# Other places for a head's loads, output transposes and gate in a differential attention stage

## What was changed

Three things move, and no instruction is added or removed. First, in SyncE's order, load_gate of a head moves from the end of its even batch to the middle of its odd batch, between the first value pages and key page 8, where load_maps of the next head stood; load_maps moves to the even batch, behind its last key page. Second, the transposes of a head's outputs move from tile 5 (blocks 1 to 3) and tile 7 (block 1) of the next head to tile 3 (blocks 3 to 5) and tile 4 (block 1), with the root and the scaling in tile 2 in place of 4 and the store at tile 6 in place of 8; the pieces of the samples take the slots that are freed. Third, ScalarE takes the gate's tanh in tiles 11 to 14 in place of 12 to 15, while VectorE's product with the gate stays in tiles 12 to 15.

```diff
--- before.py
+++ after.py
@@ -912,7 +912,7 @@
         par = lambda t: t // NT % 2
         width = lambda t: max(blocks(t), blocks(t - 2) + 2)
         V_AT = {(NT * h + 2 + g // 2, 1 + g % 2): (h, g) for h in range(HEADS) for g in range(4)}
-        O_AT = {(NT * h + NT + 5 + g // 3 * 2, 1 + g % 3): (h, g) for h in range(HEADS - 1) for g in range(4)}
+        O_AT = {(NT * h + 19 + g // 3, 3 + g if g < 3 else 1): (h, g) for h in range(HEADS - 1) for g in range(4)}
         BESIDE = [(t, j) for t in range(NTILE + 2) for j in range(1, width(t)) if (t, j) not in V_AT and (t, j) not in O_AT]
         STRIDE, LONG = 24, 31
         assert STRIDE * (NSEQ - 1) + LONG <= len(BESIDE)
@@ -1001,16 +1001,14 @@
                 h = b // 2
                 keys_sync(sp, l, b, range(KS, 8))
                 values_sync(sp, l, b, (0, 1))
-                if b % 2 and h + 1 < HEADS:
-                    load_maps(h + 1)
+                if b % 2:
+                    load_gate(h)
                 keys_sync(sp, l, b, range(8, NP))
-                if b % 2 and h + 1 < HEADS:
-                    load_values(h + 1)
+                if h + 1 < HEADS:
+                    load_values(h + 1) if b % 2 else load_maps(h + 1)
                 if b + 1 < NSEQ:
                     keys_sync(sp, l, b + 1, range(KS))
                 values_sync(sp, l, b, (2, 3))
-                if b % 2 == 0:
-                    load_gate(h)
 
         def beside_scalar(act, b, k):
             if K_AT <= k < K_AT + NP:
@@ -1176,17 +1174,17 @@
                 act.dma_start(MT[bass.ds(RW + h * P, P), 0:SEQ], cg[:, :]).then_inc(c_sto, 16)
             for t in range(NTILE + 2):
                 h, s_ = t // NT, t % NT
-                if h and s_ == 8 and t < NTILE:
+                if h and s_ == 6 and t < NTILE:
                     store_head(h - 1)
                 for j in range(width(t)):
                     if j < 2 and 1 <= t <= NTILE:
                         exp(t - 1, j)
                     if j < blocks(t - 2):
                         copy_turned(t - 2, j)
-                    if j == 0 and h and s_ == 4:
+                    if j == 0 and h and s_ == 2:
                         head_root(h - 1)
-                    if j == 0 and 12 <= s_:
-                        gate_tanh(h, s_ - 12)
+                    if j == 0 and 11 <= s_ < 15:
+                        gate_tanh(h, s_ - 11)
                     if (t, j + 1) in V_AT:
                         vh, vg = V_AT[t, j + 1]
                         t_full(act, "v", vh, vg)
@@ -1302,7 +1300,7 @@
                     beside(t, j)
                 if h and s_ == 1:
                     head_sums(h - 1)
-                if h and s_ == 4:
+                if h and s_ == 2:
                     head_scaled(h - 1)
             dve.wait_ge(o_kept, NSEQ)
             dve.tensor_tensor(osq_s[:, :, :], O_s[:, :, :], O_s[:, :, :], ALU.mult).then_inc(so_sq, 1)
```

## The computation

```python
# shapes: q, k (B, T, 4 heads, 2 maps, 64), v (B, T, 4 heads, 128)
def diff_attend(q, k, v, q_pos, k_pos, lam):
    s = jnp.einsum('bqhcd,bkhcd->bhcqk', q, k) / math.sqrt(DIFF_HEAD_DIM)
    s = jnp.where(k_pos[None, :] <= q_pos[:, None], s, -jnp.inf)
    p = jax.nn.softmax(s, axis=-1)
    attn = p[:, :, 0] - lam * p[:, :, 1]
    return jnp.einsum('bhqk,bkhe->bqhe', attn, v)

def diff_sample(q, k, v, lam, k_pool, v_pool, page_table):
    k_past = k_pool[page_table].reshape(B, -1, DIFF_HEADS, 2, DIFF_HEAD_DIM)
    v_past = v_pool[page_table].reshape(B, -1, DIFF_HEADS, DIFF_V_DIM)
    k_all = jnp.concatenate([k_past, k], axis=1)
    v_all = jnp.concatenate([v_past, v], axis=1)
    return diff_attend(q, k_all, v_all, past + jnp.arange(T), jnp.arange(past + T), lam)

# in mixer_layer
    o = attend(q, k, v, lam)
    o = rms_norm(o, subln_w, SUBLN_EPS) * (1.0 - lam_init)
    diff_out = o.reshape(B, T, DIFF_WIDTH) * jax.nn.silu(diff_gate)
```

## Baseline

| | us |
|---|---|
| time, median of 3 runs | 4932.4 |
| lowest and highest | 4929.44, 4934.56 |
| profiled execution's own time | 4932.4 |
| its span in the trace | 4930.6 |
| TensorE busy (matmuls) | 4087.3 (83%) |
| VectorE busy | 2024.3 (41%) |
| ScalarE busy | 1751.1 (36%) |
| mean granted clock of TensorE | 0.918 |

### Profiler output for the unedited kernel

How to read it: one execution, slowest core, us unless ns; L and a number is a source line. 1 busy time by engine, 2 the same in 40 slices (tenths; PEclk the granted TensorE clock), 3 DMA queues, 4 the chain that set the end, 5 groups by cost and what they waited for, 6 DMA issues and landing times.

```text
span 4930.6 us, 114295 instructions
## 1 busy us (share of the span) xinstructions
PE 4087.3 (83%) x49138; PEld 3555.5 (72%) x49138; DVE 2024.3 (41%) x4536; ACT 1751.1 (36%) x3584; POOL 481.9 (10%) x264
## 2 busy tenths in 40 slices
PE   3999998788877788867989999968888687888495
PEld 2999998677764555546989999957777455555395
DVE  4111111666645555542231111146666455555335
ACT  3000000666655565541110000036666455566111
POOL 1222221000000000001032222200000000000200
PEclk9999999799998899987989999979999899999597
DMA  4211111111104343333221121111110244353333
GB/s 161 78 74 70 69 74 61 38 43 39 39 25 146 120 161 128 95 132 121 87 80 69 67 76 65 65 61 33 42 40 27 86 146 133 96 161 97 113 119 132
DMA packets 227651, 427.63 MB, mean 87 GB/s; under 512 B 32162, under 2 KB 137636, under 8 KB 212900
## 3 DMA queue, kind: packets, MB, share of 16 engines
q1 hardware_dynamic: 213316, 339.18, 21.6%
q10 hardware_dynamic: 13824, 81.07, 4.0%
HBM read 304.91 MB, written 123.80 MB: 87 GB/s over the span
## 4 chain that ended last, share of the span: by engine, by line
PE 66%; DVE 12%; ACT 8%; issue 5%; SPq 4%; DMA 4%; POOL 1%; ACTq 0%; DVEq 0%
PE psum L1859 10%; PE psum L1860 10%; PE psum L1861 10%; PE psum L1336 4%; PE psum L1364 3%; PE psum L699 3%; PE psum L1510 3%; PE psum L1512 2%; PE psum L1511 2%; PE psum L1106 2%; PE psum L1352 2%; PE psum L696 2%; ACT arena L1146 2%; SPq L965 1%; DMA arena<-in_cache_k 1%
## 5 line engine op out<-in xcount | busy, mean ns | idle before, releaser
L1859 PE MATMUL psum<-x_hi,w_parts 128*128 128x416 f32 x2640 | 931.8, 353 | 57.4 <-POOL w_parts L1817 57.4
L1860 PE MATMUL psum<-x_lo,w_parts 128*128 128x416 f32 x2640 | 927.8, 351 | 0.0
L1861 PE MATMUL psum<-x_hi,w_parts 128*128 128x416 f32 x2640 | 927.2, 351 | 0.0
L1826 DVE TENSOR_TENSOR arena<-psum,arena 128x416 f32<-128x416 f32 x330 | 195.5, 592 | 1281.4 <-PE psum L1861 1281.1
L318 ACT ACTIVATE arena<-arena 128x256 f32<-128x256 f32 x16 | 8.2, 514 | 1541.6 <-DVE arena L442 1541.6
L1859 PEld LDWEIGHTS psum<-x_hi,w_parts 128*128 128x128 f32 x2640 | 497.1, 188 | 65.3 <-POOL w_parts L1817 60.8
L1243 DVE TENSOR_SCALAR_CACHE_REDUCE arena<-psum 128x512 f32<-128x512 f32 (+3 forms) x640 | 357.5, 607 | 356.0 <-PE psum L1336 219.6
L1861 PEld LDWEIGHTS psum<-x_hi,w_parts 128*128 128x128 f32 x2640 | 497.5, 188 | 6.6
L1860 PEld LDWEIGHTS psum<-x_lo,w_parts 128*128 128x128 f32 x2640 | 498.5, 189 | 4.4
L1336 PE MATMUL psum<-arena 64*128 64x512 f32 (+3 forms) x1280 | 327.1, 615 | 58.7 <-DMA arena<-out_proj_t 36.7
L1364 PE MATMUL psum<-arena 128*128 128x128 f32 x2176 | 315.1, 287 | 64.1 <-ACT arena L1155 46.8
(11 more groups left out here) (339 smaller groups left out, 6855.3 us busy)
## 6 DMA issues: line engine op xcount, KB each, us to landing
out_proj_t<-arena ACTq DMA_DIRECT2D x66, 1040.5 KB, 4.2
arena<-in_cache_k SPq DMA_DIRECT2D x256, 256.0 KB, 2.8
arena<-in_cache_v SPq DMA_DIRECT2D x256, 256.0 KB, 3.0
arena<-in_w_in SPq DMA_DIRECT2D x66, 512.0 KB, 3.5
arena<-out_proj_t SPq DMA_DIRECT2D x32, 1024.0 KB, 6.4
arena<-out_proj_t SPq DMA_DIRECT2D x96, 257.0 KB, 3.1
m_raw<-mixed_t SPq DMA_DIRECT2D x10, 1664.0 KB, 7.2
x_res<-x_cur SPq DMA_DIRECT2D x10, 1664.0 KB, 18.3
```

The source lines that it names most:

```text
L1826: dve.tensor_tensor(ost[:, b % 2, 1 + g * TG:1 + (g + 1) * TG], bank[q % 8][:, 0:TG], RSTD[:, cols(g)], ALU.mult).then_inc(p_ev, 1)
L1859: pe.matmul(bank[q % 8][:, 0:TG], w_hi[:, b % 3, k, :], x_hi[:, k, cols(g)], start=(k == 0), stop=False)
L1860: pe.matmul(bank[q % 8][:, 0:TG], w_hi[:, b % 3, k, :], x_lo[:, k, cols(g)], start=False, stop=False)
L1861: mm = pe.matmul(bank[q % 8][:, 0:TG], w_lo[:, b % 3, k, :], x_hi[:, k, cols(g)], start=False, stop=(k == KT - 1))
```

## Measured

New time over old: 1.0074, so slower.

The changed kernel takes 4978.1 us (median of 6 runs, 4958.5 to 4985.6), the kernel before 4938.2 us beside it (6 runs, 4929.4 to 4952.6). The ratio is 1.0074, with a 95% interval of 1.0049 to 1.0097: slower by about 37 us, where 16 us faster was forecast. The profiled execution took 4979.6 us.

A forecast was written before the change was run, and what follows sets the result against it. In prompt and sample attention TensorE carries most of the chain and waits for late key pages. Loads gain 10 us a layer, 20 in both, less 4 us for other effects: 4932 - 16 = 4916 us, between 4898 and 4934.

The forecast's parts named there:

- the earlier tanh: ScalarE's tanh in attention: can wait a little for VectorE's gate product; within 4 us taken off with other things.
- The gain from the loads: Key-page waits in attention: 4.4 us less in each of heads 0 to 2, about 3 us lost in head 3; net 20.
- The outputs and the root: Output transposes and root moved to tiles 3, 4 and 2: work unchanged, root still between two long exponentials; within the 4 us.
- The other side: Root delays value copies, output transposes lack scores: 3 us in six heads, gate load no gain; about 4945 us; slower 0.08.

## Afterwards

### Why the prediction was wrong

**The main cause.** The forecast was 16 us faster, 4916 us; the changed kernel takes 4978.1 us against 4938.2 before. The change moves the gate's load later, behind eight value pages that take SyncE about 8 us to issue, and at the same time lets ScalarE take the gate's tanh one tile earlier. In head 0 ScalarE comes to the tanh at 1606.98 us, the load is issued at 1610.05, and the tanh starts at 1615.60. That wait occurs in all eight heads, 77.5 us in all on ScalarE, and TensorE's waits for a bank that ScalarE should have emptied come to 69.3 us, against 2.1 us with the tanh put back. With the tanh put back by one tile the kernel takes 4944.7 us in place of 4978.1, although TensorE's waits for the late key page then come back, 41.4 us in place of 1.7; with the tanh left in its new tile 11 and the gate's load issued before the value pages it takes 4908.0 us. So neither the early tanh nor the load's new place costs this by itself: the cost is the pair of them.

**The step that failed.** The prediction said of the earlier tanh only that it could wait a little for VectorE's gate product, and put 4 us beside it together with other things. It never asked when the gate lands against when the tanh wants it. The trace before had both: the value pages were issued from 1591.91 to 1600.30 and the maps, whose place the gate takes, at 1600.51; with 5 to 6 us for 1 MB (an estimate, half of the 10.9 us from the maps' issue to the page's landing behind them) the gate lands at about 1606. The changed kernel bears the estimate out: 5.55 us from the gate's issue to the tanh. ScalarE comes to the new place of the tanh, behind the first copy of tile 11 (L1155), when that copy ends at 1597.41, and starts the tanh in its old place, tile 12 (L1172), at 1618.11. ScalarE of the kernel before in time:

```profile
1596.81 0.60 ACT L1155 ACTIVATE arena<-psum 128x512 f32<-128x512 f32 x1 [0.57 <-PE psum L1352]
...
1618.11 0.62 ACT L1172 ACTIVATE arena<-arena 128x512 f32<-128x512 f32 x1
```

So the old place was safe and the new one was some 8.6 us too early, which is what the changed kernel shows in head 0 (8.62 us). This one term was worth 32 to 33 us, measured twice, with the outputs in the old place and in the new one.

**The gain from the loads: right direction, too large.** The forecast was that TensorE waits 4.4 us less for the key page in each of heads 0 to 2 and 3 us more in head 3, net 20 us over both layers. In the kernel with the loads alone the waits of heads 0 to 2 fell from 47.3 to 29.8 us over both layers, 2.9 us a head, and head 3 rose from 3.2 to 10.5 us, 3.7 us a head: net 10 us of waits. For its 4.4 us the prediction took the 10.9 us from the maps' issue to the page's landing nearly in proportion to their 2.25 MB, though a part of them does not shrink with the load ahead: a key page with nothing large ahead of it lands 2.8 us after its issue in the median. In head 0 of the kernel with the loads alone the gate is issued at 1599.92 and the page's transposes start at 1608.09: 8.2 us in place of 10.9, for 1 MB less. During the wait before, the DMA engines moved 332 GB/s, at which 1 MB takes about 3.2 us (an estimate), nearer to the 2.7 us measured.

The time fell by 4 us (ratio 0.9989, interval 0.9975 to 1.0002, so no change is not excluded). Why that is less than the 10 us of waits stays open, and so does the gain's true size. The profiled execution, the fastest of the ten at 4912.4 us, has attention phases that are 18.0 us shorter than before, close to the forecast, with 10 us less of busy time of TensorE; the others took 4920.6 to 4935.7 us. The granted clock goes with this: 0.921 over the fastest execution, 0.915 over the slowest.

The clock also has a part behind each wait. The stretches that follow have their length and each engine's busy time, and granted clock, DMA share and GB/s as the last three columns. First the kernel before in head 0's wait of 8.71 us, then the kernel with the loads alone before and after its wait of 5.93 us:

```profile
1603.00:1611.00 8.00, 0.00 (x0) 0.00 (x0) 0.49 (x2) 0.00 (x0) 0.00 (x0) 0.63 0.95 332
...
1600.00:1602.00 2.00, 2.00 (x19) 1.13 (x17) 1.13 (x2) 0.96 (x2) 0.00 (x0) 1.00 0.89 276
1608.10:1611.50 3.40, 3.40 (x16) 3.27 (x16) 0.00 (x0) 0.60 (x1) 0.00 (x0) 0.51 0.20 37
1611.50:1616.00 4.50, 4.50 (x33) 2.37 (x32) 2.59 (x10) 3.82 (x9) 0.00 (x0) 1.00 0.28 104
```

And the kernel with the gate before the value pages, after its wait of 2.58 us:

```profile
1611.40:1616.00 4.60, 4.56 (x34) 3.12 (x38) 1.28 (x5) 3.06 (x8) 0.00 (x0) 1.00 0.70 195
```

After 5.93 us of standing still the clock is at half, 1.2 of 2.4 GHz, for 3.4 us, which is about 1.7 us lost on top of the wait (an estimate, half of the 3.4); after 2.58 us it is full. A wait cut from 8.71 to 5.93 us keeps this tail, and head 3, which waited 0.79 us before and 5.23 us with the new order, gets a new one. By the time of the transposes behind the waits there are six such tails in the trace before and seven with the new order, so they explain only some 2 us of the 6 us between the waits and the time. With the gate before the value pages, four of the eight heads are rid of the tail, some 7 us by the same estimate; together with 22 us less of waits for the page (19.5 in place of 41.4 us) this is most of the 37 us between that kernel (4908.0) and the one with the tanh put back (4944.7). No run separates the two. The Trainium skill (TensorE: Matmul & The Clock Gate, section "HAM oscillation — how this bites in real kernels") tells of a kernel in which every wait for a load sent the array back to half rate before the next burst; this trace agrees: with the new order of loads alone the four transposes behind the waits of 5.14 to 5.93 us took 1.11 to 1.12 us each time, against 0.66 at the full clock.

**The outputs and the root: taken as free, cost 14 us.** The prediction held that their work was unchanged and only moved. With only the output transposes, the root, the scaling and the store moved, the kernel took 4950.6 us against 4936.4. With the root and the scaling alone moved it took 4938.5 against 4941.7, which is no cost, so nothing speaks against the prediction's view that the table loads stand no worse in tile 2 than in tile 4. What was missed is that the last transpose now stands in a tile with one block of scores, where VectorE reaches its move-out, which empties the bank, only after the long combine of the tile before: 28.0 us of new waits of TensorE, 4.67 us each time. That these waits make up the 14 us is argued from the trace; the slots were not moved without the store.

**The other side.** The prediction's way to a slower kernel blamed the output transposes and the root, at 3 us in each of six heads. That is close to what the outputs did cost (14 us), but it is the smaller part; it reached 4945 only by giving the new order of loads no gain, and the wait for the gate was in none of its ways. What is in the sum: loads -4 us, outputs +14 us, tanh behind the new order +32 us, together +42 against +40 between the medians.

**What stays open.** In the traces of three kernels with the outputs moved the phases outside attention were 11 to 16 us longer than before, though none of their instructions is touched, with a granted clock of 0.93 to 0.94 against 0.96 in a stretch of the RWKV phase. In the two profiled executions of the kernels before and after, 13 of the 47 us between them lie there. The kernel with the gate before the value pages, which has the outputs moved as well, starts its attention at 1490.46 us and the changed kernel at 1495.78, and its phases outside attention are 2 us shorter than before, so this seems to belong to the single execution; it was not followed up.

### What to carry to other kernels

When a load is moved in an issue queue, write down for every consumer two times, the landing and the moment at which its engine comes to it in order, and do it anew for each consumer that the same change moves; a change that moves a load later and its reader earlier can lose what is free when either of the two is put right: here 32 to 33 us. Put a large load ahead of a train of small ones whose issue takes long, not behind it: the issuing then hides its transfer. A wait is worth more to remove than its length says when TensorE's clock is low behind it, and work moved to a slot is free only if the engine that empties its buffer reaches it as early as in the old slot.

### What the runs showed of the hardware

A key page of 256 KB lands 2.8 us after its issue in the median, and 9.22 us after it when two loads of 1 MB stand ahead on the same queue. The Trainium skill (DMA: Bandwidth & Descriptors, section "Queues, rings and completion order") says that each DMA engine consumes the descriptors of a ring in order; the trace agrees.

Issuing itself has a price: eight value pages, each with a page number read from a table, take SyncE 8.0 to 8.5 us, 1.0 to 1.07 us a page, more than the 5.55 us from the issue of the 1 MB gate load to the tanh that waits for it.

After a wait of 5.93 us TensorE ran at a granted clock of 0.51 for 3.4 us; after waits of 1.45 to 3.01 us in the kernel with the gate before the value pages the four transposes behind them took 0.66 us in four heads and 0.94 to 1.12 us in the other four, so in this kernel the clock was low behind some waits of this length and full behind others.
